# Four modulation pieces of a two-layer transformer block, moved from layer 0's expert stage into layer 1's attention

**Profiler page.** How to read it: one execution, slowest core, us unless ns; L and a number is a source line. 1 busy time by engine, 2 the same in 40 slices (tenths; PEclk the granted TensorE clock), 3 DMA queues, 4 the chain that set the end, 5 groups by cost and what they waited for, 6 DMA issues and landing times.

```text
span 2632.6 us, 33966 instructions
## 1 busy us (share of the span) xinstructions
PE 2505.9 (95%) x12794; PEld 1241.2 (47%) x12794; DVE 1501.1 (57%) x3270; ACT 562.4 (21%) x1181; POOL 457.7 (17%) x527
## 2 busy tenths in 40 slices
PE   6999999999999998999999899999999999999888
PEld 3444456647755533333333344577745433333333
DVE  3264347228778765555555566677787754354435
ACT  3211111118722100000000231488821000000002
POOL 0043200203011132222220012000011122222202
PEclk9999999999999999999999999899999999999999
DMA  9710111114032799999999810300024799999997
GB/s 379 306 26 0 68 49 39 58 22 104 14 142 82 293 392 423 423 382 404 421 408 382 329 49 1 72 2 1 2 75 160 282 402 421 420 413 421 419 406 282
DMA packets 101998, 590.73 MB, mean 224 GB/s; under 512 B 23742, under 2 KB 27078, under 8 KB 76872
## 3 DMA queue, kind: packets, MB, share of 16 engines
q1 hardware_dynamic: 81832, 535.74, 51.7%
q0 software_dynamic: 17408, 43.34, 4.3%
q10 hardware_dynamic: 2592, 9.44, 0.9%
HBM read 555.00 MB, written 45.99 MB: 228 GB/s over the span
## 4 chain that ended last, share of the span: by engine, by line
PE 77%; DMA 14%; DVE 5%; issue 2%; SPq 1%; POOL 0%; ACT 0%; POOLq 0%; DVEq 0%; ACTq 0%
PE PS L2734 28%; PE PS L1072 11%; DMA ar<-in_expert_w_gu_dram 9%; PE PS L1924 5%; PE PS L1268 5%; PE PS L1936 4%; PE PS L1947 4%; PE PS L2157 4%; PE PS L1458 4%; PE PS L1741 4%; DMA ar<-yd 1%; DMA h2d<-ar 1%; PE PS L2150 1%; PE PS L651 1%; DMA ar<-in_ada_w_dram 1%
## 5 line engine op out<-in xcount | busy, mean ns | idle before, releaser
L2734 PE MATMUL PS<-ar 128*32 128x512 f32 (+2 forms) x4608 | 1020.6, 602 | 55.4 <-DMA ar<-in_expert_w_gu_dram 41.9
L2734 PEld LDWEIGHTS PS<-ar 128*32 128x32 f32 (+2 forms) x4608 | 386.3, 138 | 685.5 <-issue 672.2
L1072 PE MATMUL PS<-ar 128*128 128x512 f32 (+1 forms) x768 | 313.9, 565 | 4.2 <-DMA ar<-in_swa_w_in_dram 2.5
L2949 DVE TENSOR_TENSOR ar<-PS,ar 128x512 f32<-128x512 f32 x48 | 33.1, 690 | 485.6 <-ACT ar L2875 485.6
L2963 DVE STREAM_TRANSPOSE ar<-ar 32x128 f32<-32x128 f32 x736 | 296.1, 402 | 10.9
L2875 ACT ACTIVATE ar<-PS 128x512 f32<-128x512 f32 x48 | 28.7, 597 | 1049.8 <-PE PS L2734 1049.8
L1072 PEld LDWEIGHTS PS<-ar 128*128 128x128 f32 x768 | 144.2, 192 | 150.2 <-issue 141.2
L3050 POOL DMA_INDIRECT ar<-h2d,ar x176 | 177.4, 1008 | 140.4 <-DVE ar L2652 57.4
L1980 DVE CUSTOM_DVE_ANT_0 ar<-PS,ar 128x640 f32<-128x640 f32 (+2 forms) x208 | 158.1, 797 | 71.8 <-PE PS L1924 71.7
L2157 PE MATMUL PS<-ar 128*128 128x512 f32 x392 | 175.2, 597 | 1.5 <-ACT ar L2288 0.9
L3058 POOL DMA_INDIRECT yd<-ar x47 | 48.7, 1035 | 711.9 <-DVE ar L2981 699.9
(11 more groups left out here) (349 smaller groups left out, 2452.5 us busy)
## 6 DMA issues: line engine op xcount, KB each, us to landing
ar<-in_expert_w_gu_dram SPq DMA_DIRECT2D x128, 2048.0 KB, 18.2
ar<-in_expert_w_down_dram SPq DMA_DIRECT2D x64, 2048.0 KB, 17.3
ar<-in_ada_w_dram SPq DMA_DIRECT2D x24, 2048.0 KB, 14.7
ar<-yd SPq DMA_DIRECT2D x36, 512.0 KB, 5.6
ar<-in_ab_w_in_dram SPq DMA_DIRECT2D x6, 2048.0 KB, 9.2
h2d<-ar ACTq DMA_DIRECT2D x18, 512.0 KB, 2.8
ar<-in_x_dram SPq DMA_DIRECT2D x8, 512.0 KB, 13.2
ar<-in_ab_w_out_dram SPq DMA_DIRECT2D x1, 4096.0 KB, 30.6
```

The costliest lines, as they stand in the source:

```text
L1072: mm = nc.tensor.matmul(out_, lhs, rhs, start=(k == 0), stop=(k == KC - 1))
L2734: mm = nc.tensor.matmul(out[at:to], lhsT[:, at:to], w[:, k, cols], start=start, stop=stop)
```

**Timings so far.**

| | us |
|---|---|
| median of 3 runs (2632.49 to 2637.51) | 2637.27 |
| the profiled execution | 2634.51 |
| its span | 2632.6 |
| output stage 0, layer 0's experts | 715 to 909, 909 to 1459 |
| layer 1's projection, attention | 1459 to 1667, 1671 to 1910 |
| output stage 1, layer 1's experts and final norm | 1910 to 2069, 2069 to 2633 |
| TensorE busy | 2505.9 (95%) |
| VectorE, ScalarE, POOL busy | 1501.1, 562.4, 457.7 |
| DMA: HBM read, written | 555.00 MB, 45.99 MB |

**Reference program.**

```python
s_c, s_cc = silu(c), silu(c_ctx)                 # two conditioning rows
for layer in (0, 1):
    sh1, sc1, g1, sh2, sc2, g2 = split(s_c @ ada_w[layer] + ada_b[layer], 6)     # the same for s_cc
    hx = rms_norm(x, norm_g[layer, 0]) * (1 + sc1) + sh1
    x = x + g1 * mixer(hx)                       # layer 0: retention and neighbourhood attention; 1: windowed attention
    hx = rms_norm(x, norm_g[layer, 1]) * (1 + sc2) + sh2
    x = x + g2 * experts(hx)                     # 32 experts, the two best of one group for each token
return rms_norm(x, final_g)
```

**Patch.** All four pieces are made one after the other inside layer 1's attention, in steps 11, 19, 27 and 35 of its 64. Their weights go through one buffer (the region of the output weights), so each load waits for the product before; the output weights are loaded behind the last. The product goes to columns 256 to 511 of bank 7. TensorE waits for `sw_o` before it and for its eviction before the values that follow. In layer 0 the places of the mid products get `running` matmuls as in layer 1, SP loads expert pieces 0, 1, 2 where it loaded the first mid piece and piece 0, and pieces 3, 4 where it loaded the second; the late loads, products, evictions and writes are gone.

```diff
+        midada = [R(WR + 1024 + 4096 * h, 4096).rearrange("p (k n) -> p k n", k=4) for h in range(2)]
+        midrow, midng = [R(TR + 1024 + 256 * i, 256) for i in range(4)], R(TR + 2048, 256)
+        MID_PS = PS[:, 7, 256:512]
+        MID_UNITS = (11, 19, 27, 35)
...
+        def ada_mid_sp(sp):
+            for i in range(4):
+                l, j = ada_of(EARLY + i)
+                for q in range(2):
+                    sp.dma_start(midrow[i][q:P:32], four(A["ada_b"][l, j * D:j * D + D])).then_inc(S("mid_in"), 16)
+            for q in range(2):
+                sp.dma_start(midng[q:P:32], four(A["norm_g"][1, 1])).then_inc(S("mid_in"), 16)
+            for i in range(4):
+                l, j = ada_of(EARLY + i)
+                if i >= 1:
+                    sp.wait_ge(*done("ada_mm", EARLY + i))
+                for h in range(2):
+                    sp.dma_start(midada[h], A["ada_w"][l].rearrange("(p k) n -> p k n", k=KC)[:, 4 * h:4 * h + 4, j * D:j * D + D])\
+                        .then_inc(S(f"ada_m{i % 2}"), 16)
+                if i >= 1:
+                    ada_mid_out(sp, i - 1)
+            ada_mid_out(sp, 3)
...
         def ada_mid_evict(dve, i):
+            if i == 0:
+                dve.wait_ge(*done("mid_in", 160))
             dve.wait_ge(*done("ada_mm", EARLY + i + 1))
+            nc.vector.tensor_tensor(midrow[i], MID_PS, midrow[i], ALU.add).then_inc(S("ada_ev"), 1)
+            if ada_of(EARLY + i)[1] == 4:
+                dve.wait_ge(*done("ada_ev", EARLY + i + 1))
                 nc.vector.scalar_tensor_tensor(out=midrow[i], in0=midrow[i], scalar=1.0, in1=midng,
                                                op0=ALU.add, op1=ALU.mult).then_inc(S("mid_rows"), 1)
...
 # att_pe
                 if i < len(us):
                     scores(i)
+                mid = layer == 1 and i in MID_UNITS
+                if mid:
+                    pe.wait_ge(*done(f"{n}_o", (i - 3) // 2))
+                    ada_mid_product(pe, MID_UNITS.index(i))
                 if 2 <= i < len(us) + 2:
                     turn(i - 2)
+                if mid:
+                    pe.wait_ge(*done("ada_ev", EARLY + MID_UNITS.index(i) + 1))
                 if i >= 3:
                     values(i - 3)
 # att_dve
                     soft(i)
+                if layer == 1 and i in MID_UNITS:
+                    ada_mid_evict(dve, MID_UNITS.index(i))
                 if 1 <= i <= len(us):
                     norm(i - 1)
 # out_sp, layer 0
                 sp.wait_ge(*done("o0q_c", 4 * QUADS[l]))
-                ada_mid_load(sp, 0)
-                moe.load(sp, 0)
+                for i in range(3):
+                    moe.load(sp, i)
 # out_pe, moe_pe
-            if l == 0:
-                ada_mid_product(pe, 0, range(0, 4))
-            else:
-                running(2)
+            running(2)
...
-            if l == 0:
-                ada_mid_product(pe, 1, range(KC))
-            else:
-                running(6)
+            running(6)
...
-                ada_late_product(pe)
 # moe_sp_all
             if l == 0:
                 sp.wait_ge(*done("o0_pe", 4))
-                ada_mid_load(sp, 1)
-                sp.wait_ge(*done("o0_h2", 2 * nt))
-                ada_mid_rows(sp)
-                for i in (1, 2, 3, 4):
-                    sp.wait_ge(*done("ada_mm", EARLY + 1 + i // 3))
-                    moe.load(sp, i)
-            else:
-                for i in (3, 4):
-                    moe.load(sp, i)
+            for i in (3, 4):
+                moe.load(sp, i)
...
-            if l == 0:
-                ada_late_load(sp, moe)
-                ada_late_rows(sp)
 # sync
             after_meet(sp, num["projc"])
+            ada_mid_sp(sp)
             out_weights(sp, 1)
```

More of the change, by code:

```diff
@@ L486, in program @@
         M_ADA, M_N1, M_PROJ, M_CORE, M_PROJB, M_ATT, M_OUT, M_ROUTE, M_MOE, M_CMB = range(1, 11)
[L490 to L495, removed]
+        ADA, EARLY = 12, 8
+        midada = [R(WR + 1024 + 4096 * h, 4096).rearrange("p (k n) -> p k n", k=4) for h in range(2)]
+        midrow, midng = [R(TR + 1024 + 256 * i, 256) for i in range(4)], R(TR + 2048, 256)
+        MID_PS = PS[:, 7, 256:512]
+        MID_UNITS = (11, 19, 27, 35)
         adaw = [[R(a, 4096).rearrange("p (k n) -> p k n", k=4) for a in pair] for pair in ((10240, 20480), (25600, 29696))]
@@ L678, in ada_mid_product, with ada_mid_out @@
+            ada_mid_out(sp, 3)
+        def ada_mid_out(sp, i):
+            l, j = ada_of(EARLY + i)
+            sp.wait_ge(*(done("mid_rows", 1) if j == 4 else done("ada_ev", EARLY + i + 1)))
+            for q in range(2):
+                sp.dma_start(four(mod[l, q, j * D:j * D + D]), midrow[i][q:P:32]).then_inc(S(f"mod_out{i % 2}"), 16)
+        def ada_mid_product(pe, i):
+            pe.wait_ge(*done(f"ada_m{i % 2}", 32 * (i // 2 + 1)))
+            for k in range(KC):
                 for c in range(4):
-                    mm = nc.tensor.matmul(MID_PS[i][32 * c:32 * c + 2], sT[:, k, :],
-                                          midada[i][k // 4][:, k % 4, c * 256:c * 256 + 256], start=(k == 0), stop=(k == KC - 1))
@@ L681, in ada_mid_product @@
-            if ks[-1] == KC - 1:
-                mm.then_inc(S("ada_mm"), 1)
+                    mm = nc.tensor.matmul(MID_PS[32 * c:32 * c + 2], sT[:, k, :], midada[k // 4][:, k % 4, c * 256:c * 256 + 256],
+                                          start=(k == 0), stop=(k == KC - 1))
+            mm.then_inc(S("ada_mm"), 1)
         def ada_mid_evict(dve, i):
-            dve.wait_ge(*done("mid_in", 96))
+            if i == 0:
+                dve.wait_ge(*done("mid_in", 160))
             dve.wait_ge(*done("ada_mm", EARLY + i + 1))
-            nc.vector.tensor_tensor(midrow[i], MID_PS[i], midrow[i], ALU.add).then_inc(S("ada_ev"), 1)
@@ L702, in ada_late_load @@
[L702 to L741, removed]
         def ada_turn(pe, s):
@@ L2258, in out_pe @@
             router(x)
-            if l == 0:
-                ada_mid_product(pe, 0, range(0, 4))
-            else:
-                running(2)
+            running(2)
             places(nq - 1)
             turn2(y, nq)
-            if l == 0:
-                ada_mid_product(pe, 0, range(4, KC))
-            else:
-                running(3)
+            running(3)
             ranks(x, y)
@@ L2791, in gate @@
                 pe.wait_ge(*done(f"{n}_hbT", b + 1))
-                if l == 0 and b == 0:
-                    pe.wait_ge(*done("ada_ev", EARLY + 1))
                 if b >= 1:
@@ L2806, in down @@
                 pe.wait_ge(*done(f"{n}_guT", b + 1))
-                if l == 0 and b == 0:
-                    pe.wait_ge(*done("ada_ev", EARLY + 2))
                 if b >= 1:
@@ L3125, in moe_sp_all @@
                     cmb_sp(sp, l)
-                if l == 0 and i == 12:
-                    ada_mid_out(sp)
-            if l == 0:
-                ada_late_load(sp, moe)
-                ada_late_rows(sp)
             if l == 1:
@@ L3412, in _ @@
                 y_load(sp, 0, t)
-            ada_late_out(sp)
             quad_sp(sp, 2)
```

30 lines of the change are left out of this document (removed).

**Predicted.** It took TensorE and DMA, within 3% in layer 0's expert stage, and TensorE alone in layer 1's attention, as bounds. 14.3 - 0.3 - 4.2 + 3.7 - 4.0 = +9.5 us gave 2646.8 us; range 2634 to 2656, its own 2641 to 2652.

**After the run.** Change in run time: +0.45%.

| | before | changed |
|---|---|---|
| median of 5 runs each, us | 2632.49 (2631.67 to 2637.51) | 2647.66 (2643.85 to 2648.46) |
| the profiled execution | 2634.51 | 2647.66 |
| its span | 2632.6 | 2645.9 |

The changed kernel is slower: the ratio is 1.0045, with a 95% interval of 1.003 to 1.006. The prediction was 2646.8 us and slower. Three of the five runs of before are the ones shown ahead of the prediction. Five runs are few for this kernel: the 28 and the 27 runs of before that went beside the experiments have medians of 2637.44 and 2636.42.

The account below looks back on a forecast made before the run.

Parts of the forecast that it names:

- Part 1, +14.3: Layer 1's attention: four products of 3.56 us add their full length, +14.3 us, between 12 and 17.6.
- The reason given for the covered eviction: Layer 1's attention: the last wait has the turn, 1.24 us, to cover an eviction of 0.42.
- Part 2, no credit for the lead: Layer 0's expert stage: loads some 20 us ahead gain nothing, as TensorE frees the buffers; 14.7 us of waits stay.
- Rival A: Layer 0's expert stage: the lead is kept, waits and half clock go, -10.0 us, 2627.3 us in all; chance 0.12.
- Part 2, -0.3 and -4.2: Layer 0's expert stage: first product's wait goes, -0.3 us; third block's 2.49 us wait and 1.7 of half clock go, -4.2.
- Part 3, +3.7: Output stage 0: large expert-load packets slow the h2 write and TensorE behind it, +3.7 us, between 0 and 4.
- its low end: Output stage 0: 0 us for the slower h2 write, since SP's x writes may be what slowed layer 1.
- Rival C: Output stage 0: the h2 write is no slower, sum +5.8 us, 2643.1 us in all; chance 0.18.
- Part 4, -4.0: End of layer 0: without late loads the last scatter lands sooner and the chain moves -4.0 us, between -3 and -4.5.
- the 0 to +1.7 that the prediction took as 0: Layer 1's projection: half clock may last longer after TensorE idles some 11 us, 0 to +1.7 us, taken as 0.
- The loads: Layer 1's attention: 16 MB take 42 us of an idle DMA; output weights wait until about 1813 us, with 100 us left.

Follow-up runs that it names:

- experiment 1: The changed kernel again with no edit, beside the kernel before: 2646.52 us over 9 runs, ratio 1.0037 to before.
- experiment 2: The changed kernel with each of the four attention products cut to one of its 8 blocks, waits, loads and evictions kept: 2635.53 us, ratio 0.9992 to before.
- experiments 3: The changed kernel with only expert piece 0 loaded at 844 us in layer 0, pieces 1 to 4 at 879 us: 2640.96 us, ratio 1.0017 to before.
- experiment 6: The changed kernel with layer 0's expert pieces 3 and 4 issued behind the sorted order, at 912 us: 2649.13 us, ratio 1.0051 to before.
- experiment 4: The changed kernel with piece 0 and 4 MB of unread 4 KB-packet loads at 844 us, pieces 1 to 4 at 879: 2644.28 us, ratio 1.0024 to before.
- experiment 5: The changed kernel with four unread 2 MB loads put back behind layer 0's last expert weights, without products: 2651.36 us, ratio 1.0051 to before.
- experiment 7: The changed kernel with piece 3's product back in output stage 0, piece 2 late in layer 0, two products left in the attention: 2636.20 us, ratio 0.9998 to before.

**Why the prediction was right.**

The forecast was +9.5 us on the profiled execution. Beside each other the kernels differ by +9.8 us by the ratio and +10.1 by the medians (experiment 1), with an interval of 6 to 13; of the +13.3 between the two profiled spans 6.5 lie where nothing was edited.

- **Part 1, +14.3.** Right: four products of 3.56 us (14.24), no wait behind any. The row of the dense early stage was the right price, not the 4.39 of the pair at the end of layer 0. The reason given for the covered eviction, the turn of 1.24 us, was not the whole one: in experiment 2 the same turn left 0.35 us of wait, and it is the length of the product that covers the softmax work queued ahead of the eviction.
- **Part 2, no credit for the lead.** Right, and the step on which the sign hung. The DMA engines fell to 0.79 in 909 to 955 us, the waits afterwards stayed (14.3 of 14.7), and experiments 3 and 6 gave 4 MB of lead away without a price beyond one wait. Rival A is out.
- **Part 2, -0.3 and -4.2.** The wait at the third block is gone, and experiment 6 shows that it belonged to the loads. The term was too big: the 2.5 us of the wait are shown, the 1.7 for the half clock behind it are not, as experiment 6 brought the wait back without it. The stage is 3.9 us shorter in one profile and 5.7 in the other, and 2.2 and 2.3 without the lower clock (estimate of experiment 1). The -0.3 isn't there: TensorE waits 1.08 us for the first gather instead (timeline at 913.43 us).

```profile
913.43 1.16 PE L2688 MATMUL PS<-cst,ar 128*128 128x128 f32 x8 [1.08 <-DMA ar<-h2d,ar]
```

- **Part 3, +3.7.** The mechanism is right and the term was too big. The write took 10.09 us, not 10.83, and the wait 1.19, not 2.46; 1.19 + 0.71 for the turns + 1.01 for the product (7.89 on the chain, 6.88 before) - 0.43 is 2.5 us at the place, and the segment grew by 1.8 and 2.2. The prediction set layer 1's product against the row at 871.56, which is one product further on than the turns of 859.94; both take 7.03 us in TensorE's timeline, so the sum is not touched. Undoing the packets alone (experiment 4) gives 1.5 to 2.0 back. Layer 1, where the term was read, also has its x writes, which the prediction had named for its low end: the same write is 0.7 us longer there beside large packets (10.83 and 10.09), and 1.7 to 2.0 beside small ones (9.44 against 7.77 and 7.46). That the x writes are the cause is not shown. Rival C (nothing) is out by experiment 4.
- **Part 4, -4.0.** Right: the scatter went from 7.34 to 3.22, the segment by -4.4, and experiment 5 gave 4.0 back. The lower clock did last longer after the gap of 10.34 us, from 1470 to about 1484 us (before: 0.71, 1.00 and 0.81 in the same windows):

```profile
1470.00:1475.00 5.00, 0.00 (x0) 0.00 (x0) 2.57 (x2) 0.14 (x1) 0.00 (x0) 0.53 1.01 406
1475.00:1480.00 5.00, 1.97 (x8) 1.57 (x8) 1.52 (x5) 1.68 (x5) 0.00 (x0) 0.50 1.06 399
1480.00:1485.00 5.00, 3.90 (x6) 1.84 (x7) 3.55 (x6) 2.36 (x6) 0.00 (x0) 0.60 0.97 370
```

The projection behind it is 0.8 us longer, in this profile by two waits for VectorE (0.64 and 0.21 us), in experiment 1 by its first product (7.20 us, 6.23 before). That is inside the 0 to +1.7 that the prediction took as 0.

- **The loads** were issued as worked out, and the output weights still had their cover (SP's timeline): they are issued at 1814.02 us, 108 us ahead of output stage 1's first product at 1921.87.

```profile
1676.01 36.44 SPq L665 DMA_DIRECT2D ar<-in_ada_w_dram  x4
...
1814.02 3.20 SPq L2011 DMA_DIRECT2D ar<-in_swa_w_out_dram  x4
```

Two terms were mis-sized, and they nearly cancel: part 3 was too dear by 1.2 to 2 us, and part 2 credited 1.7 us of clock that no run shows and 0.3 that is not there. With what was measured the sum is 14.2 + 1.8 - 2.5 - 4.4 + 0.8 = 9.9 us (an estimate; the terms are single profiles). That 2646.8 lies within 1 us of 2647.66 is luck beyond this: the medians of five runs are 15.2 us apart, the medians of more runs 10.1, and the prediction stood on a median of before of 2637.27, which with two runs more became 2632.49.

**What to carry to other kernels.**

Taking 8 MB of loads away ahead of a stage with the DMA at 0.99 left its waits for weights as they were, because later loads go through a ring of buffers that TensorE frees: look for a window in which the DMA share dips below 1, for here every lead gained before it ended there. Work moved into a stage where TensorE is busy all the time cost its full length, 3.56 us for each product, however idle the DMA was; it cost least where TensorE ran filler or waited anyway (experiment 7). And when one load replaces another, compare the packets and not only the bytes: the write on the chain took 10.09 us beside the large ones and 7.77 beside the small.

**What the runs showed that was not expected.**

- A 512 KB write of 128 rows takes 7.46 to 7.87 us beside 4 KB packets and 9.98 to 10.24 beside large ones, the DMA engines being full both times; in layer 1, with writes of x alongside, 9.44 and 10.59 to 12.79.
- 4 MB of loads behind the last weights leave the last scatter at 3.21 us, 8 MB make it 7.36: in experiments 7 and 5 the same scatter pays nothing for the first half of the loads and 4.1 us for the second.
- Runs of one kernel spread over some 13 us (before: 2630.30 to 2643.70 in 27), and profiles differ by several us in stages where nothing was edited (output stage 1: 158.6 to 163.1). Part of that is where the stretches at the lower clock fall. A segment of one profile needs a wait or a transfer beside it before it shows anything.
- A wait of 2.57 us of TensorE was followed by full clock in experiment 6, where one of 2.49 us in the kernel before stood ahead of a window at 0.66.
